# Scores of the compressed keys with the keys as the stationary operand, and an earlier load of the norm rows

### What does this kernel compute?

```python
kc = compress(k_cmp, pe_k, w1_k, w2_k)      # silu(blk @ w1) @ w2: 15 keys of 128 per group
vc = compress(v_cmp, pe_v, w1_v, w2_v)
...
s_c = jnp.einsum('bqgrd,bngd->bgrqn', qb, kc) * scale
p_c = masked_softmax(s_c, cmp_end[None, :] <= tq[:, None])
o_c = jnp.einsum('bgrqn,bngd->bqgrd', p_c, vc)
```

### Which lines change?

The compressed keys of a group, padded with zeros from 15 to 32, become the stationary operand, and the 256 queries of a head move past them. The four heads of a group write to the four groups of 32 partitions of one result, which ScalarE copies to SBUF and TensorE turns in 128x128 tiles, so that the scores stand with the tokens on the partitions as before, 32 to a head. After the weights are made, they are turned in 128x128 tiles, four heads at once. To meet them on the same partitions, the values are computed once per head, on the head's 32 partitions, with zeros in the other rows. VectorE clears the padded tiles. The total of the `fill` steps over the part is the same, and they stand at other places. At the start, the loads of three small rows of norm gains are issued ahead of the table of constants.

```diff
--- before.py
+++ after.py
@@ -157,8 +157,8 @@
     delta_goal = PRODUCTS * (N_VS - N_Z)
     mb_goal = delta_goal + PRODUCTS
     w1_goal, w2_goal = mb_goal + PRODUCTS + 4, mb_goal + PRODUCTS + 8
-    cs_goal = w2_goal + 14
-    ct_goal = [cs_goal + 2 * (i + 1) for i in range(4)]
+    cs_goal = w2_goal + 18
+    ct_goal = [cs_goal + 4]
     step_goal = [[ct_goal[-1] + 8 * i + 6, ct_goal[-1] + 8 * i + 8] for i in range(8)]
     all_goal = PRODUCTS * len(fillers)
 
@@ -276,13 +276,13 @@
         blk = E(2, CMP_LEN, BL)
         S = [E(REP, SEQ) for _ in range(2)]
         PT = [E(TT, REP, SEQ) for _ in range(2)]
-        PcT = E(HEADS, SEQ, rows=NCMP)
+        PcT, scT = E(GROUPS, SEQ), E(GROUPS, SEQ)
         w2 = E(2, DH)
-        ccT = E(GROUPS * NCMP)
-        vc = E(GROUPS, DH, rows=NCMP)
+        ccT = E(GROUPS, BL)
+        vc = E(REP, GROUPS * DH)
         s1, s1g = E(2, GROUPS * NCMP), E(2, GROUPS * NCMP)
         h1 = E(2, P)
-        sc = E(TT, HEADS, NCMP)
+        sc = E(TT, HEADS, BL)
         rt1, rt2 = E(2, SEQ, rows=ROT), E(2, SEQ, rows=ROT)
         zs = E(HEADS, SEQ)
         assert at["early"] <= OA
@@ -306,7 +306,7 @@
         sq_ok ss_mm rinv_g qk_ok bc_mm dd_ok ed_ok tab_ok pre_mm kk_ok kv_mm kv_ok qd_ok dc_ok tc_ok um0_ok um5_ok t64_ok m1_mm m1_ok c_mm um_ok
         u_mm u_ok w_ok s_mm s_ok ws_mm vn_ok o_mm sqo_ok so_mm lno_ok oa_ok
         blk_ok h1_ok sel_mm s1g_ok w1_act w2_mm w2_ok qcopy rope_ok
-        sc_mm mx_ok ex_ok pn_ok tp_mm tp_taken cs_mm cs_max cs_exp cs_ok ct_mm ct_ok pv_mm pv_ok
+        sc_mm mx_ok ex_ok pn_ok tp_mm tp_taken cs_mm cs_max cs_act cs_ok ct_mm ct_ok pv_mm pv_ok
         xq_mm xq_ok
         zsig z_ok mb_ok mixed
         lg_mm lg_sub lg_act lg_ok rt_mm pass_ok prep_ok
@@ -414,9 +414,9 @@
             sp.dma_start(X[:, 0, :], a["x"][0, 0:P, :]).then_inc(s["x_in"], 16)
             sp.dma_start(C[:, K_ID:K_ID + P], a["tab"][:, K_ID:K_ID + P]).then_inc(s["id_in"], 16)
             sp.dma_start(X[:, 1, :], a["x"][0, P:SEQ, :]).then_inc(s["x1_in"], 16)
-            sp.dma_start(C[:, P:], a["tab"][:, P:]).then_inc(s["c_in"], 16)
             gains_in(sp, ("mem_norm_g", "ffn_norm_g"), s["rows1_in"])
             sp.dma_start(rowsB[64:65, :], a["gdn_norm_g"]).then_inc(s["rows1_in"], 16)
+            sp.dma_start(C[:, P:], a["tab"][:, P:]).then_inc(s["c_in"], 16)
             def unit(n):
 
                 if n > UNITS:
@@ -795,7 +795,8 @@
             pe.wait_ge(s["w2_in"], 32)
             mm(PB[4][:, 0:GROUPS * NCMP], w2[:, 0, :], s1[:, 0, :])
             for g in range(GROUPS):
-                last = mm(PB[4][0:NCMP, 64 + g * DH:64 + (g + 1) * DH], s1[:, 1, g * NCMP:(g + 1) * NCMP], w2[:, 1, :])
+                for h in range(REP):
+                    last = mm(PB[4][BL * h:BL * h + NCMP, 64 + g * DH:64 + (g + 1) * DH], s1[:, 1, g * NCMP:(g + 1) * NCMP], w2[:, 1, :])
             last.then_inc(s["w2_mm"], 1)
             fill(w2_goal)
 
@@ -812,24 +813,26 @@
             pe.wait_ge(s["rope_ok"], 6)
             scores(0)
             pe.wait_ge(s["w2_ok"], 1)
+            for h in range(HEADS):
+                g, r = h // REP, h % REP
+                last = mm(PB[5][BL * r:BL * (r + 1), g * SEQ:(g + 1) * SEQ], ccT[:, g, :], big[:, 8 + h, :])
+            last.then_inc(s["cs_mm"], 1)
+            fill(w2_goal + 3)
+            pe.wait_ge(s["cs_act"], 1)
             for t in range(TT):
-                for h in range(HEADS):
-                    g = h // REP
-                    last = mm(PB[4][:, (t * HEADS + h) * 16:(t * HEADS + h) * 16 + NCMP], big[:, 8 + h, t * P:(t + 1) * P], ccT[:, g * NCMP:(g + 1) * NCMP])
+                for g in range(GROUPS):
+                    last = tr(PB[4][:, (t * GROUPS + g) * P:(t * GROUPS + g + 1) * P], scT[:, g, t * P:(t + 1) * P])
             last.then_inc(s["cs_mm"], 1)
             fill(cs_goal)
             pe.wait_ge(s["cs_max"], 1)
             scores(1)
             pe.wait_ge(s["cs_ok"], 1)
-            for r in range(4):
-                if r >= 2:
-                    pe.wait_ge(s["ct_ok"], r - 1)
-                for i in range(2):
-                    for t in range(TT):
-                        last = tr(PB[6 + r % 2][0:NCMP, i * SEQ + t * P:i * SEQ + (t + 1) * P], sc[:, t, 2 * r + i, :])
-                last.then_inc(s["ct_mm"], 1)
-                fill(ct_goal[r])
-            pe.wait_ge(s["ct_ok"], 4)
+            for g in range(GROUPS):
+                for t in range(TT):
+                    last = tr(PB[6][:, g * SEQ + t * P:g * SEQ + (t + 1) * P], sc[:, t, g * REP:(g + 1) * REP, :].rearrange("p h n -> p (h n)"))
+            last.then_inc(s["ct_mm"], 1)
+            fill(ct_goal[-1])
+            pe.wait_ge(s["ct_ok"], 1)
 
             def turned(i):
                 st = steps[i]
@@ -854,7 +857,7 @@
                 pe.wait_ge(s["tp_taken"], 4 * g + 4)
                 for h in range(REP):
                     o = PB[6 + h // 2][:, (h % 2) * SEQ:(h % 2 + 1) * SEQ]
-                    mm(o, vc[:, g, :], PcT[:, g * REP + h, :], True, False)
+                    mm(o, vc[:, h, g * DH:(g + 1) * DH], PcT[:, g, :], True, False)
                     for br in range(2):
                         mm(o, vtok[:, br, 0, g * DH:(g + 1) * DH], PT[br][:, 0, h, :], False, False)
                         last = mm(o[:, P:SEQ], vtok[:, br, 1, g * DH:(g + 1) * DH], PT[br][:, 1, h, P:SEQ], False, br == 1)
@@ -1341,16 +1344,20 @@
             fn(s1g[:, 1, :], PB[5][:, SEQ:SEQ + GROUPS * NCMP], ACT.Sigmoid).then_inc(s["s1g_ok"], 1)
             act.preload_act_table_set("natural_log_exp_and_others")
             act.wait_ge(s["w2_mm"], 1)
-            fn(ccT, PB[4][:, 0:GROUPS * NCMP])
-            fn(vc, PB[4][0:NCMP, 64:64 + KV].rearrange("p (a b) -> p a b", b=DH)).then_inc(s["w2_ok"], 1)
+            fn(ccT[:, :, 0:NCMP], PB[4][:, 0:GROUPS * NCMP].rearrange("p (g n) -> p g n", n=NCMP)).then_inc(s["w2_ok"], 1)
+            for h in range(REP):
+                rows = slice(BL * h, BL * h + NCMP)
+                fn(vc[rows, h, :], PB[4][rows, 64:64 + KV])
+            act.wait_ge(s["cs_mm"], 1)
+            fn(scT, PB[5].rearrange("p (g n) -> p g n", g=GROUPS)).then_inc(s["cs_act"], 1)
             out(cs_goal)
             exps(0)
             act.wait_ge(s["cs_max"], 1)
-            fn(sc, sc, ACT.Exp).then_inc(s["cs_exp"], 1)
-            for r in range(4):
-                act.wait_ge(s["ct_mm"], r + 1)
-                fn(PcT[:, 2 * r:2 * r + 2, :].rearrange("p a b -> p (a b)"), PB[6 + r % 2][0:NCMP, :]).then_inc(s["ct_ok"], 1)
-                out(ct_goal[r])
+            sc2 = sc.rearrange("p t h n -> p (t h) n")[:, :, 0:NCMP]
+            fn(sc2, sc2, ACT.Exp).then_inc(s["cs_act"], 1)
+            act.wait_ge(s["ct_mm"], 1)
+            fn(PcT, PB[6].rearrange("p (g n) -> p g n", g=GROUPS)).then_inc(s["ct_ok"], 1)
+            out(ct_goal[-1])
 
             def turned(i):
                 st = steps[i]
@@ -1671,6 +1678,9 @@
                 dr()
                 tt(dst, rt1, rt2, ALU.add).then_inc(s["rope_ok"], 1)
                 dr()
+            for v in (vc, ccT, sc):
+                dve.memset(v, 0.0)
+            dr()
             for v in range(2):
                 dve.wait_ge(s["s1g_ok"], v + 1)
                 tt(s1[:, v, :], s1g[:, v, :], PB[4 + v][:, SEQ:SEQ + GROUPS * NCMP], ALU.mult).then_inc(s["w1_act"], 1)
@@ -1701,19 +1711,19 @@
                 tt(dst, dst, bc(r, st["n"] * P), ALU.mult).then_inc(s["pn_ok"], 1)
 
             maxima(0)
-            dve.wait_ge(s["cs_mm"], 1)
-            cps = PB[4][:, 0:TT * HEADS * 16].rearrange("p (t h n) -> p t h n", t=TT, n=16)
+            dve.wait_ge(s["cs_mm"], 2)
+            cps = PB[4].rearrange("p (t h n) -> p t h n", t=TT, n=BL)
             for t in range(TT):
-                stt(sc[:, t, :, :], cps[:, t, :, 0:NCMP], SCALE, mid(C[:, K_CMPA + t * NCMP:K_CMPA + (t + 1) * NCMP], HEADS), ALU.mult, ALU.add)
-            dr()
-            sc2 = sc.rearrange("p t h n -> p (t h) n")
+                stt(sc[:, t, :, 0:NCMP], cps[:, t, :, 0:NCMP], SCALE, mid(C[:, K_CMPA + t * NCMP:K_CMPA + (t + 1) * NCMP], HEADS), ALU.mult, ALU.add)
+            dr()
+            sc2 = sc.rearrange("p t h n -> p (t h) n")[:, :, 0:NCMP]
             r1, r2 = small[:, 32:48], small[:, 48:64]
             dve.tensor_reduce(r1, sc2, AX.X, ALU.max)
             dr()
             tt(sc2, sc2, bc(r1, NCMP), ALU.subtract).then_inc(s["cs_max"], 1)
-            dve.wait_ge(s["cs_exp"], 1)
+            dve.wait_ge(s["cs_act"], 2)
             for t in range(TT):
-                tt(sc[:, t, :, :], sc[:, t, :, :], mid(C[:, K_CMPM + t * NCMP:K_CMPM + (t + 1) * NCMP], HEADS), ALU.mult)
+                tt(sc[:, t, :, 0:NCMP], sc[:, t, :, 0:NCMP], mid(C[:, K_CMPM + t * NCMP:K_CMPM + (t + 1) * NCMP], HEADS), ALU.mult)
             dr()
             dve.tensor_reduce(r2, sc2, AX.X, ALU.add)
             dr()
```

### Where does the old version spend its time?

One profiled execution on the slowest core, in us unless ns is written; L12 is line 12 of the kernel. 1 busy time (PEld: TensorE's weight loads), 2 busy tenths in 40 slices (PEclk: granted clock), 3 DMA queues, 4 the chain that ended last, 5 costly groups with the idle time before them and its releaser, 6 DMA issues.

```text
span 1436.4 us, 16716 instructions
## 1 busy us (share of the span) xinstructions
PE 1363.6 (95%) x7098; PEld 758.8 (53%) x7098; DVE 429.4 (30%) x830; ACT 211.6 (15%) x446; POOL 69.8 (5%) x69
## 2 busy tenths in 40 slices
PE   9999999999999999999999989889898999989986
PEld 7886888888888854434434423333243332432322
DVE  3664761173421242212222212122122221221222
ACT  3224213223420210000000000000000000000002
POOL 1122110000034000000000000000000000000000
PEclk9999999999999999999999999999999999999999
DMA  8443342382247989999999999999999999999995
GB/s 250 154 146 98 108 148 89 117 242 89 88 124 267 375 319 416 428 428 428 428 427 429 427 426 429 427 428 428 426 428 428 427 429 426 428 428 427 429 425 240
DMA packets 93613, 470.48 MB, mean 328 GB/s; under 512 B 8379, under 2 KB 64148, under 8 KB 68580
## 3 DMA queue, kind: packets, MB, share of 16 engines
q1 hardware_dynamic: 90228, 467.95, 80.8%
q0 software_dynamic: 656, 1.27, 0.3%
q10 hardware_dynamic: 2656, 0.19, 0.1%
HBM read 468.32 MB, written 1.05 MB: 327 GB/s over the span
## 4 chain that ended last, share of the span: by engine, by line
PE 65%; DMA 32%; DVE 1%; ACT 1%; issue 0%; DVEq 0%; SPq 0%; ACTq 0%
PE psum L512 63%; DMA early<-in_w_gate_up 15%; DMA ring<-in_w_gate_up 11%; DMA early<-in_w_down 3%; DMA ring<-in_w_down 3%; PE psum L516 2%; DMA X<-in_x 0%; ACT early L1155 0%; DVE big L1485 0%; DVE X L1485 0%; DVE spare L1485 0%; DVE big L1488 0%; ACT big L1155 0%; DVE X L1491 0%; DVE early L1488 0%
## 5 line engine op out<-in xcount | busy, mean ns | idle before, releaser
L512 PE MATMUL psum<-early,big 128*64 128x512 f32 (+1 forms) x2080 | 464.9, 591 | 33.9 <-DMA early<-in_w_gate_up 18.4
L512 PEld LDWEIGHTS psum<-early,big 128*64 128x64 f32 (+1 forms) x2080 | 143.3, 137 | 316.9 <-issue 241.9
L512 PE MATMUL psum<-spare,ring 128*128 128x256 f32 (+1 forms) x1152 | 245.6, 371 | 0.0
L512 PEld LDWEIGHTS psum<-spare,ring 128*128 128x128 f32 x1152 | 207.6, 191 | 29.1 <-issue 3.5
L512 PE MATMUL psum<-ring,big 128*64 128x512 f32 (+1 forms) x864 | 196.4, 552 | 14.9 <-DMA ring<-in_w_gate_up 10.2
L1485 DVE TENSOR_TENSOR X<-X,psum 128x1024 f32<-128x1024 f32 (+1 forms) x72 | 78.6, 1129 | 338.2 <-PE psum L512 338.2
L1155 ACT ACTIVATE big<-psum 128x512 f32<-128x512 f32 (+1 forms) x109 | 62.5, 590 | 779.9 <-PE psum L516 447.5
L512 PEld LDWEIGHTS psum<-ring,big 128*64 128x64 f32 (+1 forms) x864 | 82.1, 149 | 110.7 <-issue 77.5
L512 PE MATMUL psum<-big 128*128 128x128 f32 (+2 forms) x772 | 129.2, 396 | 0.3 <-DVE big L1485 0.3
L512 PEld LDWEIGHTS psum<-big 128*128 128x128 f32 (+2 forms) x772 | 84.0, 192 | 55.0 <-issue 54.3
L1488 DVE TENSOR_SCALAR big<-psum 128x512 f32<-128x512 f32 x64 | 41.2, 686 | 221.3 <-PE psum L512 221.3
(11 more groups left out here) (180 smaller groups left out, 728.6 us busy)
## 6 DMA issues: line engine op xcount, KB each, us to landing
early<-in_w_gate_up SPq DMA_DIRECT2D x84, 2048.0 KB, 38.6
early<-in_w_down SPq DMA_DIRECT2D x41, 2048.0 KB, 39.7
ring<-in_w_gate_up SPq DMA_DIRECT2D x31, 2048.0 KB, 39.5
ring<-in_w_in SPq DMA_DIRECT2D x34, 1024.0 KB, 5.2
spare<-in_w_gate_up SPq DMA_DIRECT2D x10, 2048.0 KB, 38.5
ring<-in_w_down SPq DMA_DIRECT2D x10, 2048.0 KB, 40.3
spare<-in_w_down SPq DMA_DIRECT2D x10, 2048.0 KB, 39.7
ring<-in_xattn_w_kv SPq DMA_DIRECT2D x4, 1024.0 KB, 4.9
```

The costliest lines, as they stand in the source:

```text
L512: return pe.matmul(out, lhsT, rhs, start=start, stop=stop)
```

### How fast was the old version?

| what | value |
|---|---|
| median of 3 runs | 1437.34 us (1436.5 to 1438.25) |
| the profiled execution: its time, its span | 1438.21 us, 1436.4 us |
| TensorE busy (matmul) | 1363.6 us, 95% of the span |
| VectorE, ScalarE, GpSimd busy | 429.4, 211.6, 69.8 us |
| chain that ended last | TensorE 65%, DMA 32% |
| HBM read | 468.32 MB |
| DMA over 20 to 300 us, over 620 to 1000 us | 129 GB/s, 428 GB/s |

### Did it help?

Run time went down by 0.6%.

The change made the kernel faster: 1429.69 us (median of 5 runs, 1427.82 to 1430.46) against 1438.25 us of the kernel before in the same rounds (1436.5 to 1440.39). The ratio is 0.994, with a 95% interval of 0.9929 to 0.9951: 8.6 us less, between 7.0 and 10.2. The profiled execution took 1427.82 us, its span is 1426.0 us.

What follows compares the result with a forecast made beforehand. TensorE was taken to bound the kernel where the change acts. Scores -2.5, turns -0.9, wait -0.4, value products +0.4 and clock -1.4 sum to -4.8 us: 1432.6 us, range 1430.8 to 1434.4.

Steps and rivals of the forecast that it cites:

- The step that failed: Product of the weights with the values, summing three branches: the predicted sum held no term for it, so no gain there.
- six more products that compute the values once per head: Compressed values: six more value products, run in column groups, were to add 0.4 us.
- Scores: Compressed scores: 16 dense instructions in four column groups replace 32 thin ones of 3.57 us, taking 1.08 us: -2.5 us.
- Clock: Behind the thin products: with dense ones the granted clock would not drop, 28 instructions taking 6.3 instead of 7.89 us: -1.4 us.
- Turns: Turns in the part of the scores: sixteen, about 0.45 us for four, become eight of 128x128: -0.9 us.
- The wait ahead of the turns: TensorE ahead of the turns: its wait of 0.37 us should go: -0.4 us.
- ScalarE's and VectorE's new work: Part of the scores: ScalarE's new copies and VectorE's clearing fit beside the slices of the weight products, no time added.
- The gain reached the end: First expert weights, issued at 436.88 us: released by the mixing, the stream full from then, so the gain reaches the end.
- The norm rows ahead of the table: Loads at the start: their new order changes nothing, as VectorE copies their columns only behind its second row scaling.
- The slower case: Column groups one after another, ScalarE copies holding TensorE 2 us, clock falling twice as long: about 1440.5 us; slower: 0.03.

### Why was the prediction right in its direction and too small?

The forecast was 4.8 us less, to 1432.6 us, with 1430.8 as its lower end; measured were 8.6 us less (7.0 to 10.2), 1429.69 us.

**The main cause.** TensorE bounds the kernel around the change: from 295 to 440 us its longest wait is 0.8 us, before and after. So a microsecond taken from it there brings the loads of the expert weights forward by as much, and from their first issue to the end it is 999.5 us before and 998.9 after. Two parts of the change took time from TensorE: the scores of the compressed keys, now dense products behind which the clock holds (5.54 us less in the traces), and the products with the compressed values, now on 128 partitions instead of 15 (2.7 us less), together 8.2 us. Only the first was in the predicted sum.

**The step that failed.** The prediction had no term for the product that sums the three branches, in which the padded values are used: it put the gain there at nothing and gave no reason. Measured are 2.7 us less, the largest term of all. In that product each head began with a product over 15 partitions, followed by products over all 128, and going to the few rows and back cost 0.34 us a head. With the values and weights padded to 128 partitions alone, in the kernel before, a stretch of four heads fell from 8.42 to 7.07 us and the total by 2.6 to 5.3 us. Padded to 32 partitions it stayed at 8.43 us. With the 15-row products of two heads side by side, so that the rows change half as often, it took 7.84 us. So the change of rows is what costs, not the number of products. A smaller term was mis-sized as well: six more products that compute the values once per head were to add 0.4 us; in column groups they added 0.02.

The profile before had the sign of it. These are the weight loads of TensorE (PEld) by shape from 362 to 380 us, before (count, busy us, mean ns, idle before them):

```profile
L512 PEld LDWEIGHTS psum<-early 128*128 128x128 f32 x32 | 5.1, 190 | 1.7 <-issue 1.3
...
L512 PEld LDWEIGHTS psum<-early 15*128 15x128 f32 x8 | 1.2, 183 | 1.1 <-ACT early L1155 0.7
```

The full-size loads stood idle for 1.7 us, 1.3 of it put down to "issue", that is, to nothing that the profile shows; with the 15-row loads' 1.1 it makes 2.8 us. In the kernel before with only the values and weights padded to 128 rows, the 40 loads of one shape stood idle for 1.3 us, of which 0.7 were for ScalarE's result at the start of the stretch; these 1.5 us less go with the 1.35 us by which the stretch became shorter:

```profile
L512 PEld LDWEIGHTS psum<-early 128*128 128x128 f32 x40 | 6.4, 191 | 1.3 <-ACT early L1155 0.7
```

With the 15-row products of two heads side by side, the idle time lies between, 1.8 and 0.4 us, and the part put down to "issue" is 0.7 us instead of 1.3.

The Trainium skill, on the page TensorEngine Tiling (Array Packing), under Key Properties, says that a change of the tiling mode, and not only of the tile, drains TensorE. The traces agree in what it costs, though they show no drain as such: 32 rows cost what 15 did, with 128 the 0.34 us a head went, and two products without a change between them shared one price of 0.39 us. Column groups have a like sign: behind the new scores the weight loads stood idle for 0.41 us, put down to "issue". What that costs was not tested alone.

**The steps that held.**

- Scores: the prediction had 2.5 us less for dense products in column groups in place of thin ones. Measured: from the sparse scores in front of them to the fill steps behind them, 4.46 us before (328.11 to 332.57) and 1.98 after, 2.48 less.
- Clock: 1.4 us less was expected, since the granted clock would not fall; the two figures that it was taken from, 7.89 and 6.3 us, make 1.6. The 48 fill instructions of the part took 12.13 us before and 10.47 after, 1.66 less. Before, 32 instructions that moved 15 columns each ran for 3.57 us, and then the granted clock was 0.60 and 0.54, near half, the lower level of 1.2 GHz; TensorE was busy in every window. With the same thin products mixed with dense ones in the kernel before, it stayed at 1.00, the level of 2.4 GHz, and the stretch took 9.62 instead of 11.30 us. The Trainium skill, on the page TensorE: Matmul & The Clock Gate, under What's actually happening, says that activity is what releases the throttle. Here TensorE, busy in every window with the products of 15 moving columns, did not keep it released.
- Turns: eight full turns in place of sixteen of 15 columns took 0.88 us instead of 1.76, as expected (0.9).
- The wait ahead of the turns went: with the scores of the sparse branch in front of it, 2.26 us fell to 1.72, 0.54 less (0.4 expected).
- ScalarE's and VectorE's new work cost nothing: TensorE has no wait for them in the part.
- The gain reached the end: in the two profiles the expert weights were issued 9.76 us earlier, and the span is 10.4 us shorter. Of that, 1.37 us come from the start of the kernel, as the last point says.
- The norm rows ahead of the table were said to change nothing, and in the totals this held: alone they gave a ratio of 1.0002 (0.9993 to 1.0012), and with the old order put back the changed kernel took 1429.01 us. The earlier rows did not bring on the work behind them: TensorE's products with 40 stationary columns, which wait for VectorE, start at 11.94 us before and 12.08 after. The two profiles differ by about 1.4 us behind that, since the granted clock fell to 0.50 in one and not in the other. With the old order it fell in three profiles, in which TensorE had waited 0.62 to 1.21 us for a norm row, and held in three in which it had waited 0.25 us at most. That the wait is the cause was not tested.

The six terms of the two parts (2.48 + 1.66 + 0.88 + 0.54 - 0.02 + 2.7) add up to 8.24 us of the 8.6 measured; the difference is inside the interval. The slower case that the prediction named, with column groups one after another, copies that hold TensorE and a clock that falls for longer, did not come; its terms add up to about 1441 us rather than the 1440.5 given.

### What carries over to other kernels?

When a change pads an operand, follow the padded tile to every product that reads it: here half as much again as was forecast lay in a product whose columns were the same. Look at the weight loads by shape, and where loads wait for "issue" next to products on fewer rows, price the change of rows. On an engine that is always busy, a row of thin products cost twice here: its own time, and the lower clock of what stood behind it; mixing them with dense ones gave the second part back (1.68 us) without any change of the arithmetic.

### What was not expected of the hardware?

- A block of products on 15 or 32 rows between products on 128 cost 0.34 to 0.39 us, whether one or two products were in it; filling the other rows with zeros took that cost away (7.07 instead of 8.42 us for four heads).
- Eighteen instructions in place of six for the compressed keys and values, the values in four column groups, took 0.79 us instead of 0.77.
- At the start, three of six profiles with the same order of loads had the granted clock fall to about half, and three had not; the 32 instructions with 40 stationary columns took 5.07 us in one of the former and 3.58 in one of the latter.
